# A two-layer hybrid decoder step: loop, barriers and norm order replaced by one straight program

## The edit

The loop, the layer block and both barriers go. Both layers are written out in one block; every wait is against a semaphore of its own layer or a count that runs on. In parts:

- x's transposition moves into that block. SP issues constants, x, then at once the four chunks of u, with B's two loads between them and the remaining 2 MB of constant tables behind u. The vector and exponent loads move from SP to ACT's queue, ahead of C's.
- Norm 1 and norm 2 are applied at the drain. PE multiplies weights by `raw` (h times the norm weight, no root), u's blocks are drained by DVE with a product by `rstd`, and `xn` is made for the later units. `mean_square` is one product of the pre-added squares, in front of block 2 of u or of up0. wo, up and down are also drained by DVE; ACT squares the hidden blocks.
- The layer-1 parameters are loaded, and its S5 angles, powers, B and block matrices are made, inside layer 0's MLP (DVE `after_up`, ACT `at_up`, PE `in_up`, and between chunks of the down product). The block matrices come in four slices instead of two, in layer 0 in x0 before blocks 5 and 7 and in x1 before blocks 1 and 3.
- The chunk inputs move by one block to x1 blocks 4 to 7; pairs are joined after convolution block 5 (layer 0) or 13 (layer 1); the tanhs run as far as v's block 1 in layer 0 and qk's block 1 in layer 1.
- The first Toeplitz half moves from v's block 4 to g's block 0, the second from z's block 1 to 3; the second S5 outputs from z's block 3 to 6; the S5 states and dt product from z's block 7 to behind z.
- The softplus moves behind retention's masking and the GELU products; ACT stores the S5 states and takes the softplus exponential after the copies of v and of the outputs.
- The final norm: PE transposes the unscaled rows, and ACT and DVE apply the root, now one value per row, while draining.

The diff, indentation ignored, cut:

```diff
+        rstd_t = ctx.enter_context(nc.sbuf_tensor("rstd", [P, TOK], F32))
...
+CONV_TANH_AT = [
+    {**{("x1", 5 + i): [2 * i, 2 * i + 1] for i in range(3)}, **{("qk", b): [6 + b] for b in range(8)},
+     ("v", 0): [14], ("v", 1): [15]},
+    {**{("x0", 2 + k): [k] for k in range(6)}, **{("x1", b): [6 + b] for b in range(8)}, ("qk", 0): [14], ("qk", 1): [15]},
+]
+JOIN_AFTER = [5, 13]
...
-        nc.all_engine_barrier(sems_to_clear=sem_range)
...
+                            if lyr == 0 and name == "u" and c in (1, 3):
+                                parameters_b(0, c // 2)
+                        if lyr == 0 and name == "u":
+                            sp.dma_start(arena[:, O_CONST + C_FIRST:O_CONST + CONST_W], t["consts"][:, C_FIRST:CONST_W])\
+                              .then_inc(tables_in, 16)
...
+                    def in_u(b):
+                        if b == 1 and with_prep:
+                            s5_vectors()
+                        elif b == 2:
+                            mean_square("n1", sq_n1, 1)
+                    unit("u", raw, ready="raw_ready", before=in_u)
...
-                named("v", xn, before=lambda b: s5_toeplitz(0) if b == 4 else None)
-                named("g", xn, before=lambda b: s5_outputs(0) if b == 4 else None)
+                    def in_g(b):
+                        if b == 0:
+                            s5_toeplitz(0)
+                        elif b == 4:
+                            s5_outputs(0)
...
                     def in_z(b):
-                    if b == 1:
+                        if b == 3:
                             s5_toeplitz(1)
-                    elif b == 3:
+                        elif b == 6:
                             s5_outputs(1)
-                    elif b == 7:
-                        s5_states_and_steps()
-                named("z", xn, before=in_z)
+                    unit("z", xn, before=in_z)
+                    s5_states_and_steps()
...
-                sum_squares("n2", zr, range(NB), "squares", NB // 2)
...
+                    def in_up(j):
+                        def at_block(b):
+                            if (j, b) == (0, 2):
+                                mean_square("n2", sq_n2, 2)
+                            if prep_next:
+                                vectors, s5_vectors, c_and_states, s5_input_matrices = prep_next
+                                if (j, b) == (0, 4):
+                                    vectors()
+                                elif (j, b) == (0, 7):
+                                    s5_vectors()
+                                elif (j, b) == (2, 5):
+                                    c_and_states()
+                                elif (j, b) == (2, 7):
+                                    s5_input_matrices(0)
+                                elif (j, b) == (3, 5):
+                                    s5_input_matrices(1)
...
+                    def keep_u(b):
+                        dve.wait_ge(proj_filled, block_at(lyr, "u") + b + 1)
+                        V.tensor_tensor(u[:, b, :], banks[b % 4][:, 0:TOK], rstd, ALU.mult).then_inc(dve_drained, 1)
+                    inverse_root("n1", rstd, rstd)
+                    for b in range(4):
+                        keep_u(b)
+                    for k in range(NB):
+                        V.tensor_tensor(xn[:, k, :], raw[:, k, :], rstd, ALU.mult).then_inc(s["xn_ready"], 1)
+                    keep_u(4)
+                    if first:
...
+                        angles()
+                        halve_conv()
+                    keep_u(5)
+                    if first:
+                        powers()
+                    keep_u(6)
+                    if first:
+                        input_factors()
+                    keep_u(7)
...
+                            dve.wait_ge(proj_filled, block_at(lyr, f"up{j}") + b + 1)
+                            V.scalar_tensor_tensor(hid[:, 8 * j + b, :], banks[b % 4][:, 0:TOK], 0.0, rstd, ALU.max, ALU.mult)\
+                                .then_inc(dve_drained, 1)
+                            after_up(j, b)
...
-        with nc.Fori(0, DEPTH) as lyr:
-            with nc.Block() as block:
-                layer(nc, block, t, lyr)
-            nc.all_engine_barrier(sems_to_clear=sem_range)
```

More of the change, by code:

```diff
@@ L139 @@
 SB_W = max(O_SM + 2048, O_M + NB * TOK)
-O_HID = O_R
+O_HID = O_Z
+O_RAW = O_U4
 UNITS = ["u", "x0", "x1", "qk", "v", "g", "z", "s5a", "s5b", "gate0", "reto", "gate2", "gate1", "ssdo", "wo",
[L145 to L167, removed]
@@ L247, in build_trunk @@
-        s = {n: sem(n) for n in names}
-        all_sems = w_landed + [chunk_used, proj_filled, proj_drained] + bank_filled + bank_drained \
[L249 to L255, removed]
-        def filled(eng, name):
-            eng.wait_ge(bank_filled[FILL[name][0]], FILL[name][1])
@@ new lines, in mixer, with exponentials @@
+                    filled(act, "sc")
+                    is_drained(copy(cols, bank("sc")[:, 0:232]), "sc")
+                    for tb in range(2):
+                        filled(act, f"sb{tb}")
+                        is_drained(copy(btok[:, tb, :], bank(f"sb{tb}")[:, :]), f"sb{tb}")
+                    def exponentials(m):
+                        drained(act, f"sa{m}")
+                        if m >= 1:
+                            filled(act, f"sy{m - 1}")
+                        for h2 in range(2):
+                            nc.scalar.activation(ex[:, h2, :], seg[:, h2, :], ACT.Exp).then_inc(s["exp_ready"], 1)
@@ new lines, in ssd_v, with in_reto, gate2_block @@
+                    def ssd_v(blk, b):
+                        return vs[:, blk, b:b + 1]
+                    def in_reto(b):
+                        exponentials(b)
+                        if b % 2:
+                            outer_products(8 + b // 2, ssd_v)
+                    drain_unit(lyr, "reto", lambda b, ps: copy(u[:, b, :], ps), before=in_reto)
+                    def gate2_block(b, ps):
+                        act.wait_ge(s["gates_m"], 9 + b)
+                        return tanh(zr[:, b, :], ps)
@@ new lines, in mixer, with ssdo_block @@
+                    drain_unit(lyr, "gate1", lambda b, ps: tanh(qk[:, b, :], ps), before=in_gate1)
+                    def ssdo_block(b, ps):
+                        act.wait_ge(s["gates_m"], 17 + b)
+                        return copy(u[:, b, :], ps)
+                    drain_unit(lyr, "ssdo", ssdo_block)
+                    fetch_sqrt_table()
+                    for k in range(NB):
+                        unit_drained(act, lyr, "wo", k + 1)
+                        copy(xn[:, k, :], h[:, k, :], prm[:, PR_N2 + k:PR_N2 + k + 1]).then_inc(s["xw2_ready"], 1)
+                        nc.scalar.activation(sq_n2[:, k, :], h[:, k, :], ACT.Square).then_inc(s["squares2"], 1)
@@ L1721 @@
+                for lyr in range(DEPTH):
+                    layer(lyr)
 _INS = ["x_prompt", "x_sample", "state_s5_re", "state_s5_im", "state_ssd", "state_conv", "state_ret", "norm1_w", "w_in",
```

2481 lines of the change are left out of this document (1337 added, 1144 removed).

## The computation

```python
xn = rmsnorm(h, norm1_w)
u, z, xbc, dt, q, k, v, g, gates = split(xn @ w_in)          # 10256 columns
y_a = GLU(gelu(S5(u)) @ w_s5_out)                            # complex diagonal state space
y_b = group_rmsnorm(SSD(conv_silu(xbc), dt) * silu(z)) @ w_ssd_out
y_c = (head_norm(retention(rotary(q), rotary(k), v)) * silu(g)) @ w_ret_out
h += (sig(g0) * y_a + sig(g1) * y_b + sig(g2) * y_c) @ w_out
h += square(relu(rmsnorm(h, norm2_w) @ w_mlp_up)) @ w_mlp_down
```

## The kernel as it stood

| | |
|---|---|
| median of 3 runs | 1706.75 us (1706.3 to 1708.2) |
| the profiled execution's own time | 1706.23 us |
| its span, first to last instruction | 1704.1 us |
| mean granted PE clock | 0.979 of full |
| PE busy | 1611.4 us, 95% |
| DVE, ACT, POOL busy | 756.4, 427.4, 144.8 us |
| DMA | 239.66 MB, 141 GB/s over the span |

### Its profile

How to read it: one execution, slowest core, us unless ns; L and a number is a source line. 1 busy time by engine, 2 the same in 40 slices (tenths; PEclk the granted TensorE clock), 3 DMA queues, 4 the chain that set the end, 5 groups by cost and what they waited for, 6 DMA issues and landing times. The chain is left out here.

```text
span 1704.1 us, 21831 instructions
## 1 busy us (share of the span) xinstructions
PE 1611.4 (95%) x8030; PEld 1367.5 (80%) x8030; DVE 756.4 (44%) x2145; ACT 427.4 (25%) x1159; POOL 144.8 (8%) x258
## 2 busy tenths in 40 slices
PE   6999899799999999999889998998999999999996
PEld 4888789688787888888768987977887878888885
DVE  2978942545655221100058897516556631211002
ACT  2234234333342111100022332533323321110001
POOL 0003700000210000000000064000003000000000
PEclk9999999999999999999989998998999999999998
DMA  9534332385375344444193343233934844444440
GB/s 226 154 100 131 95 99 88 93 260 185 112 226 169 126 134 148 148 148 148 59 230 114 93 134 98 75 118 118 262 128 137 247 132 143 133 148 148 148 148 25
DMA packets 293681, 239.66 MB, mean 141 GB/s; under 512 B 31870, under 2 KB 292590, under 8 KB 293374
## 3 DMA queue, kind: packets, MB, share of 16 engines
q1 hardware_dynamic: 209632, 198.60, 37.9%
q10 hardware_dynamic: 83956, 39.84, 8.7%
HBM read 217.69 MB, written 20.99 MB: 140 GB/s over the span
## 5 line engine op out<-in xcount | busy, mean ns | idle before, releaser
L470 PE MATMUL psum<-arena 128*128 128x264 f32 x4864 | 1107.3, 387 | 9.2 <-DVE arena L1578 5.0
L470 PEld LDWEIGHTS psum<-arena 128*128 128x128 f32 x4864 | 919.2, 190 | 175.6 <-issue 6.9
L815 ACT ACTIVATE arena<-psum 128x264 f32<-128x264 f32 (+15 forms) x530 | 207.0, 412 | 782.9 <-PE psum L470 395.7
L801 PE MATMUL psum<-arena 128*128 128x264 f32 x1024 | 229.2, 385 | 0.0
L801 PEld LDWEIGHTS psum<-arena 128*128 128x128 f32 x1024 | 194.0, 189 | 34.9
L1595 DVE TENSOR_TENSOR arena<-arena x64 | 27.8, 435 | 199.1 <-ACT arena L1144 199.1
L1410 DVE SCALAR_TENSOR_TENSOR arena<-arena 128x128 f32<-128x128 f32 x256 | 71.6, 352 | 79.1 <-ACT arena L815 79.1
L1600 DVE TENSOR_TENSOR arena<-arena x16 | 7.0, 435 | 222.1 <-ACT arena L815 222.1
L815 ACT ACTIVATE arena<-psum,arena 128x128 f32<-128x128 f32 x256 | 69.6, 384 | 32.5 <-DMA out_new_ret_s<-arena 17.1
L1144 ACT ACTIVATE arena<-psum 128x264 f32 x64 | 25.1, 393 | 203.6 <-PE psum L470 203.6
L818 ACT ACTIVATE arena<-psum 128x264 f32<-128x264 f32 x96 | 38.0, 396 | 134.3 <-PE psum L470 134.3
(11 more groups left out here) (235 smaller groups left out, 1278.4 us busy)
## 6 DMA issues: line engine op xcount, KB each, us to landing
arena<-in_w_in SPq DMA_DIRECT2D x80, 1024.0 KB, 5.4
arena<-in_w_mlp_up SPq DMA_DIRECT2D x32, 1024.0 KB, 5.3
arena<-in_w_mlp_down SPq DMA_DIRECT2D x32, 1024.0 KB, 5.0
arena<-in_w_s_out SPq DMA_DIRECT2D x16, 1024.0 KB, 5.4
arena<-in_state_ret ACTq DMA_DIRECT2D x16, 512.0 KB, 4.7
out_new_ret_s<-arena ACTq DMA_DIRECT2D x16, 512.0 KB, 4.8
arena<-in_state_ssd ACTq DMA_DIRECT2D x16, 512.0 KB, 4.7
arena<-in_w_ret_out SPq DMA_DIRECT2D x8, 1024.0 KB, 4.9
```

Of the source, the lines that this page charges most:

```text
L470: mm = pe.matmul(banks[b % 4][:, 0:TOK], ring[:, c, k, (b % 2) * P:(b % 2) * P + P], rhs[:, k, :], start=(k == 0), stop=(k == 7))
L801: mm = pe.matmul(banks[2 * half + b][:, 0:TOK], ring[:, c, k, b * P:(b + 1) * P], hid[:, 8 * c + k, :], start=(c == 0 and k == 0), stop=(c ...
L815: return nc.scalar.activation(out, in_, ACT.Copy, scale=scale)
```

## On the chip

Run time went down by 3.0%.

The changed kernel takes 1654.05 us (median of 3 runs, 1652.93 to 1657.92) where the kernel before takes 1706.75: a ratio of 0.9695 (0.9668 to 0.9721). The profiled execution is the longest of the three, 1657.92 us with a span of 1656.0. In a later set the same kernel had a median of 1657.93 (5 runs, 1656.8 to 1659.2) beside 1706.93 for the kernel before. So the totals of the changed kernel differ by some 4 us between these two sets, those of the kernel before by 0.2.

A forecast was written before the change was run, and what follows sets the result against it. PE was taken as the bound, busy 1611.4 of 1704.1 us, with 92.7 us idle nearly all there was to win. Terms summed to -70.5 on 1706.2, giving 1635.7; with 0.5 for the median, 1636 us, range 1618 to 1657.

The forecast's parts named there:

- Retention: z's end to s5a: masking waits and slow clock go, a 3.9 us wait behind z comes; -9 per layer, -18 in all.
- Rival 2: Waits return elsewhere: retention stays late (+18), layer 1's Toeplitz wait too (+9.4), DVE late everywhere; 1663 us, chance 0.17.
- Toeplitz: PE's waits at the Toeplitz blocks: gone in layer 1, 6 us left in layer 0; -11.1 with slow clock.
- Start: Program head: u's first product at 15 us (13.5 to 17) instead of 23.45; -8.5 (6.5 to 10 less).
- Rival 3: Loads queued ahead of x0's first chunk bind the start, so the head gains nothing (+8.5); 1645 us, chance 0.14.
- S5 slices: S5 block matrices: layer 1's wait goes (-1.8), layer 0 waits 4 us (0 to 9), net +2.2; together +0.4.
- Norm 2: Between wo and up0: sixteen instructions and a wait become one product of two; -4.1 per layer, -8.2.
- boundary and preparation: Layer 0's down product to layer 1's u: idle time and slow clock go, 2 us allowed for new waits; -13.4.
- End: Down product's end to program end: 20.6 us becomes some 9 us; -11.7 (10 to 13).
- Loops: The up units' runtime loop of four turns: no gap shown between its instructions, so unrolling gains nothing.
- Rival 4: Straight program's instructions arrive late: 56 fetches at 1.66 us each cost PE 93 us; 1729 us, chance 0.02.

The follow-up runs named there:

- the early outputs: Changed kernel with the second Toeplitz half back before z's block 1 and the second S5 outputs back before block 3: 1644.4 us.
- the second experiment: Changed kernel with DVE's softplus behind sample state 1 and z's gates behind state 2, instead of both ahead of state 0: 1647.12 us.

## Review

### Why the prediction was right, and where it was off

The direction and the range held: 1654.05 lies between 1618 and 1657. With the range there was luck: it is 3 us from the upper end, and the median of the repeat, 1657.93, lies beyond it. The likeliest time, 1636, was 18 us too low, and on the profiled executions the sum missed by 22. PE's waits come to 54.9 us in all (89.4 before), where some 35 were forecast. Point by point:

- **Retention: the step that failed.** At its place the term is nearly right: z to s5a is 7.4 and 7.8 us shorter (predicted 9), the masking wait is gone, and the new wait behind z is 3.69 us where 3.9 was forecast (with what follows it, the early outputs put its price at 5.3 and 5.6). What failed is its last sentence, that the sample states start some 6 us later on DVE but "are paced by PE's spreads over 16 blocks". They are paced by DVE's queue and by one landed store each: the move gave 6.6 and 7.1 us back, 13.7 of the 22. ACT's waits for the stores stood in the trace of before (17.1 us in 6 times); the prediction makes nothing of them, and PE hardly waited there then. Rival 2 named this outcome in its first half, "retention stays as late as it was (+18)": that half alone, 1636 + 18, is the measured time, though the stretch accounts for 16.5 of the 22 missed and other terms for the rest. Its second half was wrong, and so was its reason: it was the softplus and z's gates that made DVE late, as the second experiment shows, not the preparation or the drains.
- **Toeplitz: right in layer 1** (-10.7 against -9.4), **wrong in layer 0**, where the wait is 10.2 us instead of 6. The last tanh was placed 4.5 us behind v's start; DVE's last product ends 7.1 us behind it. ACT's wait for the tails, 2.8 us, in front of the tanh accounts for half of the difference: with the tanhs ahead of that wait the product ends 5.8 us behind v's start, and there DVE has no idle time before it. The matrices, with POOL's scan beside them, take 30.2 us from the clearing's start to the last copy where 28.4 was taken. ACT's rows:

```profile
169.32 0.29 ACTq L1058 DMA_DIRECT2D out_new_conv_s<-arena  x1
171.70 0.45 ACT L905 ACTIVATE arena<-arena 128x288 f32<-128x288 f32 x1 [2.80 <-DMA out_new_conv_s<-arena]
```

- **Start: mechanism right, size off.** The seventh load let PE begin at 9.34, a little beyond the 7 to 9 us put for it, and u at 16.1 instead of 15. The term then forgot that u's first block is slow: its instructions follow each other at 0.42 us on the average (6.67 / 16) where full speed gives 0.224. That is 3.1 us, 0.9 more than the first two blocks lost before (9.37 against 7.2). Rival 3, the loads, did not come: no block of u waits for a chunk.
- **S5 slices.** Waits of 2.1, 0.5 and 0.5 us, 3.2 in all where 4 were allowed; the stretch grew by 3.2 instead of 2.2.
- **Norm 2** -4.7 per layer (-4.1 predicted), **boundary and preparation** -16.1 (-15.2 with the slices of layer 1). The one new wait that was foreseen there, at the exponent vectors, is 1.01 us (1.1 predicted). The moved products show as 5.6 us more in up2 and 1.75 in each of up3 and the first two quarters of the down product, and as 9.2 (a wait of 1.8 with them) and 3.7 us less in x0 and x1 of layer 1.
- **End** -10.6 (-11.7). PE has its last product 1649.1 us into the span, and the last store is issued at 1652.06:

```profile
1645.87 1.91 PE L875 MATMUL psum<-arena 128*128 128x128 f32 x16
...
1648.93 0.20 PE L886 MATMUL psum<-arena 128*8 128x1 f32 x2
...
1652.06 0.32 SPq L429 DMA_DIRECT2D out_y_sample<-arena  x1
```

- **gate0 to wo** was put at nothing and moved by -1.7 in one layer and +1.4 in the other. All of that lies in ssdo, where PE's waits for DVE are the same (L1844, 5.0 us in all): the step takes 31.52 us at a granted clock of 1.00 and 33.21 or 32.91 at 0.95, and the repeat of the changed kernel has 31.53 where its first profile has 32.91. So it is a fall of the clock that comes in some executions of one kernel and not in others, and can't be put down to the change. The windows view of ssdo in layers 0 and 1, first of the kernel before, then of the changed one:

```profile
547.17:580.38 33.21, 30.72 (x130) 25.13 (x128) 11.96 (x22) 3.14 (x8) 0.00 (x0) 0.95 0.40 127
1386.07:1417.59 31.52, 29.03 (x129) 23.95 (x128) 11.96 (x22) 3.14 (x8) 0.00 (x0) 1.00 0.41 134
```

```profile
546.44:577.96 31.52, 29.03 (x129) 23.95 (x128) 11.97 (x22) 3.14 (x8) 0.00 (x0) 1.00 0.41 134
1351.45:1384.36 32.91, 30.42 (x129) 24.97 (x128) 11.97 (x22) 3.14 (x8) 0.00 (x0) 0.95 0.39 128
```

- **Loops.** Unrolled, up1 takes the 28.61 us that it took as a turn of the loop. The Trainium skill (Runtime: NRT & Kernel Launch, Instruction fetch mechanics) says that a taken branch stalls the engine when its target lies outside the window of fetched pages. Whether that is so for these loops the trace doesn't say; by the same 28.61 us no price of a branch is visible for PE. Rival 4, instructions that come late, found nothing either: there are 63 fetches instead of 56, and no wait in PE's list is without a named releaser.
- **Open.** The gains at norm 2, the layer boundary and the end are read off PE's timeline, where the old waits are gone; no run puts one of these parts back alone.

### What to carry to other kernels

A wait that is removed on the engine at the bound moves only that engine; what it does next must be followed to the next engine that was hidden behind the old wait, and that engine's own waits (here ACT's, for stores to land) tell how much of the gain it will give back. When a ring of buffers is refilled by an engine in strict order, issue what is ready to go out before waiting for what must come back. And of two edits that shorten the same stretch, the one that moves the whole chain (the early outputs, 5.3 us) keeps its gain, while the one that moves PE past the chain (the softplus, 9 us) keeps a quarter.

### What the runs showed that was not expected

- A large clearing on DVE has 1.66 us of idle time ahead of it, without a releaser, in each layer of both kernels; it goes when the clearing does. The idle time and the row together are 8.54 us, 1.04 ns for each of 8192 columns; whether something precedes the clearing or the row shows it too short, no run tells.
- A 512 KB store of a state landed 3.2 us after its issue when it went out alone (340.78 to 344.03, where ACT's next load is issued on its landing), and 8.9 us (344.74 to 353.68) when a load of 512 KB had been issued just ahead of it and a 1 MB chunk of weights followed. The lock step of load and store made each pair meet; the later stores of layer 0 took 7.7, 7.2, 7.7 and 4.7 us. That the company causes the difference is likely, but no run varied it alone.
- PE's slow first block at the start moved with PE's own first instruction (6.65 us at 12.82, 6.67 at 16.08), while the windows view gives a granted clock of 1.00 for 15 to 20 us. In the changed kernel the products of that block follow each other at 0.44 us up to 21.9 us and at 0.22 behind. In the kernel before they do the same at layer 1's start, 0.44 us up to 863.7 and 0.22 behind, and there the column has 0.50 and then 1.00:

```profile
861.00:863.70 2.70, 2.70 (x7) 2.08 (x8) 2.70 (x10) 0.00 (x0) 0.00 (x0) 0.50 1.11 333
863.80:866.00 2.20, 2.20 (x11) 1.86 (x11) 0.14 (x1) 0.00 (x0) 0.00 (x0) 1.00 1.12 311
```

  So at the program's start the spacing of the instructions, not that column, shows the lower of the two levels (1.2 and 2.4 GHz).
